# Down halves sent one by one, earlier in GpSimd's order, and subtractions of 128 columns

### What does this kernel compute?

```python
def sq_relu_mlp(h, w_up, w_down):                 # first block, D_FF = 4096, two layers
    return jnp.square(jax.nn.relu(h @ w_up)) @ w_down

def conv_gated_mlp(n, w_up, conv_w, w_down):      # second block, D_FF_2 = 2816, two layers
    gate, up = jnp.split(n @ w_up, 2, axis=-1)
    gate = causal_dwconv(gate, conv_w)
    return (jax.nn.silu(gate) * up) @ w_down

def first_block(x, ...):
    for layer in range(DEPTH):
        h = rmsnorm(x, mix_norm[layer])
        y = mixer_ab(h, ...) if layer % 2 == 0 else mixer_c(h, ...)
        x = x + y
        x = x + sq_relu_mlp(rmsnorm(x, mlp_norm[layer]), w_up[layer], w_down[layer])
    return rmsnorm(x, final_norm)

def second_block(x, meta_tokens, ...):
    h = jnp.concatenate([meta, x], axis=1)
    for l in range(DEPTH):
        n = rms_norm(h, norm_mix[l])
        h = h + hybrid_mixer(n, ...)
        n = rms_norm(h, norm_ffn[l])
        h = h + conv_gated_mlp(n, w_up[l], conv_ffn[l], w_down[l])
    return h[:, N_META:]
```

### What was edited?

Every down half now has a transfer of its own. GpSimd sends down half 0 ahead of s4's subtraction and half 1 ahead of s3's, each after the high part of that half; other down halves go at their own places. Each of the four semaphores counts single halves in turn. Apart from that, every subtraction of a piece or a half is cut into instructions of 128 columns, for all pieces of the kernel.

```diff
--- before.py
+++ after.py
@@ -291,22 +291,18 @@
         self.op_of[p] = len(self.ops)
         self.index = {op: n for n, op in enumerate(self.ops)}
         self.low, self.sent, low, sent = [], {}, 0, [0] * LOWS
-        for o, (kind, _, part) in enumerate(self.ops):
+        for o, (kind, _, _) in enumerate(self.ops):
             low += kind != "down"
             self.low.append(low)
-            if kind == "down" and part == 0:
-                n = len(self.sent) // 2 % LOWS
-                before, sent[n] = sent[n], sent[n] + 16 * len(self.transfers(o))
-                self.sent[o] = self.sent[o + 1] = (n, before, sent[n])
+            if kind == "down":
+                n = len(self.sent) % LOWS
+                sent[n] += 16
+                self.sent[o] = (n, sent[n])
         self.sums, sums = {}, 0
         for feed in self.feeds.values():
             for q in feed["pieces"]:
                 sums += len(SUMS)
                 self.sums[q] = sums
-
-    def transfers(self, o):
-
-        return [(o, 2)] if self.place[o] + 1 < 2 * W_SLOTS else [(o, 1), (o + 1, 1)]
 
     def used(self, n):
 
@@ -649,7 +645,7 @@
 
     def low_landed(o):
 
-        return low_of[order.sent[o][0]], order.sent[o][2]
+        return low_of[order.sent[o][0]], order.sent[o][1]
 
     def first(u):
 
@@ -800,45 +796,37 @@
     @block.gpsimd
     def _(pool):
 
-        def send(first):
-
-            n, before, _ = order.sent[first]
-            if before:
-                pool.wait_ge(low_of[n], before)
-            for o, halves in order.transfers(first):
-                _, p, part = order.ops[o]
-                slot, at = order.half(o)
-                w = width_of(o)
-                pool.wait_ge(w_hi, o + halves)
-                into = wl[:, slot, at:at + w]
-                if halves == 2:
-                    into = wl[:, :, :].rearrange("p s c -> p (s c)").rearrange("p (h c) -> p h c", c=KT // 2 * P)[
-                        :, order.place[o]:order.place[o] + 2, 0:w]
-                    source = stream[p, :, 0:2 * w].rearrange("p (h c) -> p h c", h=2)
-                else:
-                    source = stream[p, :, part * w:part * w + w]
-                pool.dma_start(into, source, accum_op=ALU.add).then_inc(low_of[n], 16)
+        def send(o):
+
+            _, p, part = order.ops[o]
+            slot, at = order.half(o)
+            w = width_of(o)
+            n, count = order.sent[o]
+            if count > 16:
+                pool.wait_ge(low_of[n], count - 16)
+            pool.wait_ge(w_hi, o + 1)
+            pool.dma_start(wl[:, slot, at:at + w], stream[p, :, part * w:part * w + w], accum_op=ALU.add)\
+                .then_inc(low_of[n], 16)
 
         def subtract(o):
             slot, at = order.half(o)
             n = width_of(o)
             source = weights_of(o)
             pool.wait_ge(w_hi, o + 1)
-            for a in range(0, n, 2 * P):
-                z = min(a + 2 * P, n)
+            for a in range(0, n, P):
+                z = a + P
                 i = pool.tensor_tensor(wl[:, slot, at + a:at + z], source[:, a:z],
                                        wh[:, slot, at + a:at + z].bitcast(F32), ALU.subtract)
             i.then_inc(w_lo, 1)
 
         for o, (kind, _, part) in enumerate(order.ops):
-            ahead = o + 1 < len(order.ops) and order.ops[o + 1][0] == "down"
-            if kind == "s3" and ahead:
-                send(o + 1)
-            if kind == "down":
-                if part == 0 and order.ops[o - 1][0] != "s3":
-                    send(o)
-            else:
+            down_next = order.ops[o + 2 - (kind == "s3"):][:1]
+            if kind in ("s4", "s3") and down_next and down_next[0][0] == "down":
+                send(o + 2)
+            if kind != "down":
                 subtract(o)
+            elif order.ops[o - 1 - part][0] != "s3":
+                send(o)
 
     @block.tensor
     def _(pe):
```

### What does the profiler show before the change?

How to read it: one execution, slowest core, us unless ns; L and a number is a source line. 1 busy time by engine, 2 the same in 40 slices (tenths; PEclk the granted TensorE clock), 3 DMA queues, 4 the chain that set the end, 5 groups by cost and what they waited for, 6 DMA issues and landing times.

```text
span 2865.3 us, 48112 instructions
## 1 busy us (share of the span) xinstructions
PE 2743.7 (96%) x18436; PEld 2466.0 (86%) x18436; DVE 2025.9 (71%) x3159; ACT 1326.3 (46%) x2353; POOL 1600.8 (56%) x1815
## 2 busy tenths in 40 slices
PE   9989999999999999999899999999999899989999
PEld 6767898877788888998799999999988799978897
DVE  7957566577755658897644778886798645578886
ACT  4454454555445454443353444555443244344453
POOL 5426566555666665442225588885542125578884
PEclk9999999999999999999999999999999999999999
DMA  5203665632265665223324244445322233334445
GB/s 180 66 23 86 158 152 150 173 107 74 76 160 142 157 160 144 100 73 99 95 83 135 62 119 129 119 128 144 112 82 80 80 101 124 94 97 127 119 126 140
DMA packets 143331, 327.87 MB, mean 114 GB/s; under 512 B 24960, under 2 KB 63232, under 8 KB 142848
## 3 DMA queue, kind: packets, MB, share of 16 engines
q1 hardware_dynamic: 73104, 245.98, 26.2%
q0 software_dynamic: 20656, 56.63, 11.5%
q10 hardware_dynamic: 49344, 22.19, 2.9%
HBM read 306.15 MB, written 18.61 MB: 113 GB/s over the span
## 4 chain that ended last, share of the span: by engine, by line
PE 58%; DVE 17%; POOL 8%; DMA 8%; issue 5%; ACT 3%; ACTq 0%; SPq 0%; DVEq 0%; POOLq 0%
PE acc L867 14%; PE acc L1160 12%; PE aux L1102 8%; POOL w_lo L829 8%; DMA w_lo<-in_stream 8%; PE acc L1357 5%; PE acc L1164 3%; PE acc L916 3%; PE aux L1371 3%; DVE index_score L3337 2%; PE acc L1338 2%; PE aux L1338 2%; DVE best L3330 2%; PE acc L900 1%; ACT w_hi L1607 1%
## 5 line engine op out<-in xcount | busy, mean ns | idle before, releaser
L829 POOL TENSOR_TENSOR w_lo<-w_raw,w_hi 128x256 fp32r<-128x256 f32 x1168 | 1038.2, 961 | 881.3 <-ACT w_hi L1607 881.1
L1607 ACT ACTIVATE w_hi<-w_raw 128x512 fp32r<-128x512 f32 (+2 forms) x612 | 458.7, 752 | 207.5 <-PE acc L867 142.5
L829 POOL TENSOR_TENSOR w_lo<-weight_sum,w_hi 128x256 fp32r<-128x256 f32 x384 | 388.0, 1035 | 189.9 <-ACT w_hi L1607 188.6
L867 PE MATMUL acc<-n_hi,w_hi 128*128 128x264 f32 (+1 forms) x1368 | 350.1, 319 | 4.8 <-POOL w_lo L829 2.0
L867 PE MATMUL acc<-n_lo,w_hi 128*128 128x264 f32 (+1 forms) x1368 | 339.0, 311 | 0.0
L867 PE MATMUL acc<-n_hi,w_lo 128*128 128x264 f32 (+1 forms) x1368 | 338.2, 310 | 0.0
L1102 PE MATMUL aux<-token_sum_hi,w_hi 128*128 128x264 f32 (+1 forms) x1024 | 292.9, 286 | 16.3 <-POOL w_lo L829 10.6
L1160 PE MATMUL acc<-hidden_hi,w_hi 128*128 128x512 f32 x688 | 276.2, 401 | 21.0 <-DMA w_lo<-in_stream 19.8
L1102 PE MATMUL aux<-token_sum_lo,w_hi 128*128 128x264 f32 (+1 forms) x1024 | 290.8, 284 | 0.0
L1102 PE MATMUL aux<-token_sum_hi,w_lo 128*128 128x264 f32 (+1 forms) x1024 | 290.8, 284 | 0.0
L1607 ACT ACTIVATE w_hi<-weight_sum 128x512 fp32r<-128x512 f32 x192 | 120.9, 631 | 342.0 <-DVE weight_sum L2796 248.6
(11 more groups left out here) (527 smaller groups left out, 6826.2 us busy)
## 6 DMA issues: line engine op xcount, KB each, us to landing
w_raw<-in_stream SPq DMA_DIRECT2D x420, 512.0 KB, 3.7
w_lo<-in_stream POOLq DMA_DIRECT2D x79, 512.0 KB, 5.8
w_lo<-in_stream POOLq DMA_DIRECT2D x34, 256.0 KB, 7.9
unit_blocks<-unit_scratch ACTq DMA_DIRECT2D x26, 256.0 KB, 4.1
w_raw<-in_stream SPq DMA_DIRECT2D x16, 384.0 KB, 3.3
w_lo<-in_stream POOLq DMA_DIRECT2D x14, 384.0 KB, 5.3
unit_scratch<-unit_staged ACTq DMA_DIRECT2D x20, 256.0 KB, 2.8
saved_x<-x SPq DMA_DIRECT2D x2, 2112.0 KB, 10.1
```

The costliest lines, as they stand in the source:

```text
L829: i = pool.tensor_tensor(wl[:, slot, at + a:at + z], source[:, a:z], wh[:, slot, at + a:at + z].bitcast(F32), ALU.subtract)
L867: last = pe.matmul(o, w[:, slot_of(p), P * b:P * b + P], r, start=(b == 0 and i == 0), stop=(b == n - 1 and i == 2))
L1607: act.activation(wh[:, slot, at_:at_ + n], weights_of(o), ACT.Copy).then_inc(w_hi, 1)
```

### How fast was the old version?

| | |
|---|---|
| median of 3 runs | 2869.03 us |
| profiled execution's own time | 2867.55 us |
| its span | 2865.3 us |
| TensorE matmul busy | 2743.7 us (96%) |
| VectorE busy | 2025.9 us (71%) |
| GpSimd busy | 1600.8 us (56%), 1815 instructions |
| ScalarE busy | 1326.3 us (46%) |
| low-part transfers issued by GpSimd | 131 |

### What did the forecast say?

TensorE was taken to bound the kernel, busy 2743.7 of 2865.3 us. Minus 15 us of transfer waits plus 22 us of new TensorE waits gave +7 on 2869, so 2876 us, 8 in 10 between 2846 and 2902.

### Faster or slower?

The edit cost 1.9% of the run time.

The changed kernel takes 2925.85 us (median of 4 runs, 2917.79 to 2930.48) beside 2870.45 us for the kernel before on the same chip: a ratio of 1.0192, 95% interval 1.0176 to 1.0209, 55 us slower. The prediction had 2876 us and at most 2902.

The account below looks back on a forecast made before the run.

Parts of the forecast that it names:

- TensorE's new waits there: In the two gated MLPs: 11 us of new TensorE waits in each, plus 22 us.
- 0.10 us for each old instruction: GpSimd's subtractions, 1680 of 256 columns becoming 3360 of 128: 0.10 us more for each old one, 168 us in all.
- 26 us for subtractions and 21 us for issues: GpSimd in 1660 to 1990 us, gated MLPs: 260 subtractions add 26 us and 21 more issues add 21 us.
- 311 us of GpSimd's work beside TensorE's 316: Gated MLPs, 1660 to 1990 us: GpSimd's work rises from 263.6 of 330 us to 311, beside TensorE's 316.
- the 19.8 us of these: Down products' wait for their accumulating transfer, placed in the first MLPs: 19.8 us, with 11.0 us in the gated ones.
- GpSimd's waits for ScalarE: Gated MLPs: 52.3 + 13.5 us that depend on TensorE giving slots back and can't all be filled.
- two later splits: Gated MLPs: the fourth sum's subtraction now also waits for two later splits; no size of its own.
- 15 us off the down products' waits for their transfers: Down products: half of their 30.8 us of waits for the accumulating transfer go, minus 15 us.
- Outside the gated MLPs the forecast held: Over most of the kernel, GpSimd's added work fits into idle time: GpSimd is busy 1600.8 us.

### Why was the prediction wrong: GpSimd's idle time in the gated MLPs lies in a round, and TensorE's new waits there were put far too low?

**The main cause.** The loss comes from the subtractions of 128 columns in the two gated MLPs. Those two take 70.1 us longer from their first to their last down product, everything else 6.7 us less. With the small width alone the kernel took 2906.6 us, with the new transfers alone 2866.2, and with the whole change but 256 columns in the gated MLPs alone 2858.3, against 2870 before and 2926 with the whole change (each is a median). So the width alone costs 36 us, the transfers alone give 4 back, and together they cost 55: the two parts don't add up, and the 23 us left over belong to their combination.

**A small subtraction costs more than half of a wide one: a term that was mis-sized, but not the one that failed.** The forecast added 0.10 us for each old instruction, from a one-column memset. The sum of the subtractions' busy time grew from 1540.8 to 1915.7 us over 1680 old instructions: 0.22 us each. The durations (min/median/max ns) show it in two of the groups of GpSimd's work on `w_lo`, first before the change:

```profile
L829 POOL TENSOR_TENSOR w_lo<-weight_sum,w_hi x384: 717/1072/1758, 273.7 to 2824.6; 128x256 fp32r<-128x256 f32 x192
```

and after it:

```profile
L818 POOL TENSOR_TENSOR w_lo<-weight_sum,w_hi x768: 447/716/1312, 273.5 to 2888.9; 128x128 fp32r<-128x128 f32 x192
```

At best 447 ns for 128 columns and 717 for 256: two small ones take 177 ns more than a wide one. At the median it is 2 x 716 - 1072 = 360 ns. They are slower with VectorE at work: over all of GpSimd's subtractions, those with VectorE busy beside them for over 90% of their time have medians of 1042 ns (256 columns) and 697 ns (128), those with VectorE all but idle 736 and 462. The Trainium skill says, in the GPSIMD Engine Reference, section Instruction dispatch, that every instruction passes a software dispatcher on each of GpSimd's cores; the trace agrees that there is a price for each instruction, and shows its size only for this shape.

In the gated MLPs, where the loss is, this error was nearly made good by another. The forecast added 26 us for subtractions and 21 us for issues to GpSimd's work in the first gated MLP, 47 in all. From the MLP's first to its last down product it grew from 265.6 to 317.9 us, by 52: the small width is worth 45.7 of them, measured against the same kernel with 256 columns there, and the new issues the small rest.

**Idle time inside a round isn't free: the step that failed.** The forecast set 311 us of GpSimd's work beside TensorE's 316 in the first gated MLP and counted 11 us of new TensorE waits in each of the two, 22 together. They lost 35 us each, 70 together. TensorE's waits for GpSimd's low parts grew there from 9.7 to 60.7 us, 25 in each in place of 11, while 21.4 us of waits for transfers went away (of the 19.8 us of these that the forecast took for the first MLPs, 12.4 lay in the second gated one). The rest of the 70 is other idle time of TensorE and some 20 us more of busy time, which no run takes apart. The forecast did say that GpSimd's waits for ScalarE couldn't all be filled, but gave the wrong reason, that ScalarE depends on TensorE giving slots back. What ScalarE waited for there, before the change already, was VectorE's first weight sum and hardly TensorE. These are its waits in the first gated MLP of the kernel before (us, times, longest; L1607 is ScalarE's rounding, L2796 the sum, L1164 a down product):

```profile
ACT w_hi L1607 <- DVE weight_sum L2796: 77.6, 17, 6.1
...
ACT w_hi L1607 <- PE acc L1164: 3.5, 4, 1.0
```

A pair of products is one round through all engines: VectorE multiplies the gate by the norm and makes the first weight sum of the next pair (s1), ScalarE rounds it, GpSimd subtracts it and the next three factors up to s4, TensorE multiplies up to s4, and only then can VectorE begin again. One round of the changed kernel, in the timeline (start, us, engine, line, operation, count; idle before), GpSimd first, then VectorE, then ScalarE. L818 is GpSimd's subtraction, L808 its issue, L2798 VectorE's taking of a product, L3271 the gate multiply, L2784 the first weight sum, L1595 ScalarE's rounding:

```profile
1711.64 3.03 POOL L818 TENSOR_TENSOR w_lo<-weight_sum,w_hi 128x128 fp32r<-128x128 f32 x4 [1.31 <-ACT w_hi L1595]
1714.64 2.88 POOL L818 TENSOR_TENSOR w_lo<-w_raw,w_hi 128x128 fp32r<-128x128 f32 x4
1717.49 2.18 POOL L818 TENSOR_TENSOR w_lo<-weight_sum,w_hi 128x128 fp32r<-128x128 f32 x4
1719.62 0.85 POOL L808 DMA_DIRECT2D w_lo<-in_stream  x1
1720.22 1.97 POOL L818 TENSOR_TENSOR w_lo<-weight_sum,w_hi 128x128 fp32r<-128x128 f32 x4
...
1724.46 3.59 POOL L818 TENSOR_TENSOR w_lo<-w_raw,w_hi 128x128 fp32r<-128x128 f32 x8
1729.97 3.04 POOL L818 TENSOR_TENSOR w_lo<-weight_sum,w_hi 128x128 fp32r<-128x128 f32 x4 [1.93 <-ACT w_hi L1595]
...
1724.01 0.43 DVE L2798 TENSOR_TENSOR unit_a<-aux,kept_product 128x264 f32<-128x264 f32 x1 [1.09 <-PE aux L1090]
1724.47 4.15 DVE L3271 TENSOR_TENSOR unit_a<-unit_a,norm_scale 128x528 f32<-128x528 f32 x1
1728.55 0.68 DVE L2784 TENSOR_TENSOR weight_sum<-w_raw 128x512 f32<-128x512 f32 x1
...
1729.26 0.63 ACT L1595 ACTIVATE w_hi<-weight_sum 128x512 fp32r<-128x512 f32 x1 [7.40 <-DVE weight_sum L2784]
```

GpSimd subtracts s1 from 1711.64 and s4 until 1722.2. TensorE's product of s4 lets VectorE in at 1724.01. Its gate multiply, which reads two tensors of SBUF, then lasts 4.15 us, about as long as GpSimd's eight subtractions go on beside it; before the change the same operation took 0.78 us on average in this MLP. Only behind it come the sum, ScalarE, and at 1729.97 GpSimd again, which had run dry for 1.93 us. The round takes 18.3 us. GpSimd's idle time in it is the time in which the others hand the work on, so work that lengthens GpSimd's own part of it lengthens the round.

Before the change it was another operation of VectorE that stood so long, the subtraction that makes the low part of the hidden values (L3213, on two tensors of SBUF too). It stands just ahead of s4's product in VectorE's order, so it is in the round as well: in 13 of 18 rounds VectorE went from it to s4's product without a pause. One of them, with GpSimd's subtractions (L829) beside it:

```profile
1732.31 1.88 POOL L829 TENSOR_TENSOR w_lo<-square_sum,w_hi 128x256 fp32r<-128x256 f32 x2
1733.72 3.21 POOL L829 TENSOR_TENSOR w_lo<-w_raw,w_hi 128x256 fp32r<-128x256 f32 x4
...
1732.60 4.90 DVE L3213 TENSOR_TENSOR hidden_lo<-unit_b,hidden_hi 128x528 fp32r<-128x528 f32 x1 [0.45 <-ACT hidden_hi L2124]
1737.42 0.42 DVE L2810 TENSOR_TENSOR unit_a<-aux,kept_product 128x264 f32<-128x264 f32 x1
1737.88 0.71 DVE L3283 TENSOR_TENSOR unit_a<-unit_a,norm_scale 128x528 f32<-128x528 f32 x1
```

The same counted over the 18 rounds of the first gated MLP in each kernel (mean us, from the starts and ends of these rows; the gate multiply without the MLP's first one, which took 3.6 us in the kernel before, and the low part over all 19):

| kernel | whole round | s1's start to s4's end on GpSimd | s4's end to the next s1 | gate multiply | low part of hidden values |
|---|---|---|---|---|---|
| before | 16.65 | 8.55 | 8.07 | 0.78 | 3.43 |
| new transfers, 256 columns | 17.02 | 9.78 | 7.25 | 2.93 | 0.92 |
| old transfers, 128 columns | 18.04 | 9.63 | 8.33 | 2.34 | 1.94 |
| whole change | 18.76 | 10.67 | 8.09 | 3.06 | 3.00 |
| whole change, 256 columns in gated MLPs | 17.01 | 9.73 | 7.28 | 2.93 | 0.93 |
| the last, with five memsets in each half | 17.32 | 10.59 | 6.74 | 1.59 | 1.90 |

From s1 to s4 the width adds 1.08 us, the issue moved ahead of s4 adds 1.23, and together they add 2.12: the two nearly sum. (The 1.23 hold a wait too: ahead of its issues GpSimd stood 12.8 us, in 17 waits, for ScalarE's high parts with 256 columns, since s4 now comes behind two later splits, as the forecast had said. With 128 columns 1.3 us of that are left.) The second stretch is where they don't: the moved issue takes 0.82 us off it when the subtractions are wide, and 0.24 when they are small. Against the kernel with 256 columns in the gated MLPs, the whole change makes a round 1.75 us longer; 18 such rounds in each of two MLPs are 63 us, beside the 60.7 us measured for the two MLPs. The last two columns add what neither part did alone: only with the whole change are both operations of VectorE long, 6.1 us together against 3.9 with 256 columns in the gated MLPs and 4.2 before. How much of that is on the path was not separated.

**Why not simply "GpSimd is full".** Five one-column memsets in each half lengthened the stretch from s1 to s4 as much as the small width did (10.59 against 10.67 us), yet cost only 14 us over both gated MLPs. The second stretch got shorter (6.74 us), and the gate multiply fell to 1.59 us. That is consistent with VectorE getting its turn while GpSimd writes a memset, which it doesn't between two subtractions, but no run shows it by itself. The Trainium skill, in the GPSIMD Engine Reference, section Key points, says that GpSimd shares its SBUF interfaces with VectorE and that instructions of VectorE with two SBUF inputs contend for them. The trace agrees: in the kernel before, the gate multiply took 0.71 us where it stood clear and the hidden values' subtraction 4.90 us beside six of GpSimd's; after the change the gate multiply took 4.15 beside eight. What this contention alone costs stays open, since no run had small subtractions with VectorE's multiply out of their way; it was stretched to 2.93 us also in kernels that lost little.

**The gain was there, and nearly all of it.** The forecast took 15 us off the down products' waits for their transfers. They fell from 30.8 to 6.4 us, and to 1.8 with the transfers alone. But with the transfers alone the time fell by 4 us only: TensorE's waits for GpSimd's low parts rose from 15.6 to 37.1 us. An issue of 1.2 us on average put ahead of s4's subtraction lands in the same round: it made GpSimd's part of it 1.23 us longer and the whole round 0.37.

**Where idle time was really free.** Outside the gated MLPs the forecast held: GpSimd's added work cost nothing. What lies outside them went from 2201.7 to 2195.0 us. With 256 columns in the gated MLPs alone and 128 elsewhere, the kernel is 8 us under the one with 256 throughout (ratios to the kernel before 0.9960, 0.9945 to 0.9975, and 0.9989, 0.9979 to 0.9998).

**A tempting wait that cost nothing.** In the changed kernel GpSimd stands 42.9 us for landings of halves sent four transfers earlier, as each of four semaphores now counts single halves. With seven semaphores the kernel took 2926.8 us against 2925.9.

### What carries over to other kernels?

Before work is added to an engine with idle time, look at what ends that idle time: if it is a handover in a round that comes back to the same engine, added work can lengthen the round though the engine is idle for a fifth of it. How much is not one for one: here a round grew by 0.37 us for 1.23 us from an issue, by 1.39 for 1.08 from the small width, and by 2.11 for 2.12 from both. Price a smaller instruction from a pair of measured sizes of the same operation while its neighbours run, not from the smallest operation in the trace: here 0.22 us for each halved instruction, not 0.10. And where stages differ in slack, choose the width for each stage: 128 columns in the loose ones and 256 in the tight ones gave the only kernel here that is faster by more than 0.2% (0.4%).

### What did the runs show of the hardware that was not expected?

- One VectorE multiply of 128x528 with both inputs in SBUF took 4.15 us while GpSimd ran eight subtractions without a gap, against 0.71 us where it stood clear. Halving the subtractions' width did not let it in sooner: in one round each it took 3.31 us beside four of 256 columns and 4.15 beside eight of 128. In the kernel before another such operation took 4.90 us beside a run of six subtractions of 256.
- Beside other VectorE work a half of 512 columns took GpSimd 3.03 us in four instructions; while VectorE was held, two halves took 3.59.
- One-column memsets of GpSimd between subtractions overlap them: 630 in one gated MLP added 37.5 us of busy time, though one alone takes 0.10 us, and with them the same multiply fell to 1.59 us on average.
